# Splitting every weight tile on GpSimd in four pieces of 256 columns instead of, in most stages, one of 1024

## The chip, the cores and the metric

One core of one Trainium2 chip runs the kernel. The metric is the device time of one execution in microseconds (us), median of three runs: 3497.0 us before the change (3496.24 to 3499.75). TensorE does the matrix products, VectorE, ScalarE and GpSimd the elementwise work, and SyncE's queue issues the loads.

## The reference

Two blocks follow each other on 512 latent tokens and 256 context tokens, width 1024, all in fp32. Cut to the shape of the work:

```python
def first_block(x, ctx, ...):          # two layers
    # layer 0: chunk_mlp + differential attention, @ even_w_out; swiglu
    # layer 1: windowed attention with a sink,     @ odd_w_out;  swiglu
    h = h + g1 * y
    h = h + g2 * swiglu(modulate(h, ...), ffn_w_in[l], ffn_w_out[l])
    ...
def second_block(x, ctx_2, ...):       # two layers
    # layer 0: HGRN2 scan in both directions, @ hg_w_out
    # layer 1: MLA attention,                 @ mla_w_out
    x_lat = x_lat + gt_l * _rmsnorm(y_lat, norm_post[i])
```

What matters here is that each of these `@` is a product of a weight matrix that is read once from memory with 512 or 768 tokens.

## The kernel before

Activations lie transposed: channels on the 128 partitions, tokens along the free dimension. T is 768 (latents and context) and LAT is 512 (latents alone, from the middle of layer 1 of the first block on). The work is a row of stages, in this order: even, even_out, ffn_in0, ffn_out0, odd, odd_out, ffn_in1, ffn_out1, hg, hg_out, mla_low, mla, mla_out. Between them stand norms, numbered 0 to 8 (norm 1 is ahead of ffn_in0, norm 3 ahead of ffn_in1, norm 6 after hg_out).

**Every product is made of three.** An fp32 weight tile of 128x1024 is split in a high part (rounded to the type fp32r) and a low part (the rest); the activation is split as well, and TensorE adds high x high, high x low and low x high. For each block of 128 columns of a weight tile it so runs three products over 512 tokens, or six of 384 tokens where there are 768. In the stages that end in `_out` a tile holds eight such blocks; one step k of such a product is four blocks, 12 matmuls over 512 tokens.

**The path of a weight tile.** Weights of most stages come in stream A through the ring `ringA`, with RA = 4 slots. For each tile: SyncE's queue waits on `readA` until TensorE has done with what the slot held (L435), issues the load (L436), GpSimd waits for its landing (L562) and splits it: the function `split` (L547 to L556) writes the high part into the same slot of `ringB_r` (L551, a multiplication by one), waits until that is done (`drain`), and subtracts the high part from the tile in `ringA_r` (L554), after which it raises `splitA`. TensorE waits for `splitA` of that tile (L647 or L784) and reports `readA` at its end. GpSimd takes the tiles strictly in the order of the stream, and its program is nothing but these splits.

**Which stages have how many tiles.** On GpSimd: even 20 (another ring, pieces of 256), even_out 8 (256), ffn_in0 44, ffn_out0 24, odd 12 (256), odd_out 8, ffn_in1 44, ffn_out1 24, hg_out 12, mla_low 4, mla_out 16; in mla it splits 16 gate tiles in pieces of 256 with code of its own (L580 to L589). In hg it does nothing: there VectorE and ScalarE split.

**ffn_in1** (L840 on) is written out for 11 groups of four tiles, slots 0 to 3. Slots 0 and 1 are taken together, eighth by eighth (k = 0 of slot 0, k = 0 of slot 1, k = 1 of slot 0, and so on), so both are reported free only at the end of the pair; then slots 2 and 3 follow one after the other. Before the last eighth of slots 0 and 1 stand 32 small matmuls of another product (L750).

**The `_out` stages** (L762 on) run over two halves of the output, g = 0 and 1. In ffn_out1 the first two tiles of each half serve one step k each, the other ten two. In the second half the last four steps are turned round (for each of the four output blocks, all four steps), so the last two tiles are both needed at the start of this tail. ScalarE (L1711) makes the high part and VectorE (L2269) the low part of the activation for step p, in a ring of four steps, which frees by tiles. VectorE also adds products to the residual (L2287) and sums squares for the next norm (L2336, and L2334 in ffn_out1, 1024 columns). In mla_out GpSimd's second tile waits for VectorE's last work of mla (L564).

Of the kernel before, what the change touches and what calls it, by code (L numbers as in the profile page):

```python
# [15 lines left out]
D = 1024  # L16
# [16 lines left out]
RA, RB, RC = 4, 5, 4  # L33
# [57 lines left out]
def build(nc, streamA, streamB, streamC, x_in, ctx2_in, smalls_in, consts_in, lvl_in, sgu_in, out):  # L91
    with ExitStack() as ctx:
# [5 lines left out]
        def sem(name):  # L98
            if name not in sems:
                sems[name] = ctx.enter_context(nc.semaphore(name))  # L100
            return sems[name]

        def both(name, shape):

            with nc.sbuf_tensor(name, shape, F32) as v:
                pass
            return v, sb(name + "_r", shape, F32R)
# [9 lines left out]
        ringA, ringA_r = both("ringA", [P, RA, D])  # L117
        ringB, ringB_r = both("ringB", [P, RB, D])
# [54 lines left out]
        def readA_after(name, g, k):  # L173
            return RA + START_A[name] + g * COUNT[name][1] + k + 1

        def mla_landed(h, e):

            return 16 * (START_A["mla"] // RA + 1) + (h - e) * 8
# [13 lines left out]
        def gate_high(e):  # L192

            return x_r[:, 4 * e:4 * e + 4, LAT:T]
# [5 lines left out]
        def readB_after(name, g, k):  # L200
            return RB + START_B[name] + g * RB + k + 1

        def landedA_at(name, g, k):
            return 16 * ((START_A[name] + k) // RA + 1) + g * (16 * COUNT[name][1] // RA)
# [7 lines left out]
        def landedB_at(name, g):  # L212
            return 16 * (START_B[name] // RB + 1) + g * 16
# [123 lines left out]
        def high_slot(name, s):  # L337

            return (s + 3) % RA if name == "mla_out" else s
# [204 lines left out]
        @block.gpsimd  # L544
        def _(pool):

            def split(ring, ring_r, slot, high_r, high_slot, done, n=D // 4):  # L547

                parts = [slice(at, at + n) for at in range(0, D, n)]
                for t in parts:  # L550
                    nc.gpsimd.tensor_tensor(high_r[:, high_slot, t], ring[:, slot, t], ones[:, 0:1].broadcast_to([P, n]), ALU.mult)  # L551
                pool.drain()
                for t in parts:
                    last = nc.gpsimd.tensor_tensor(ring_r[:, slot, t], ring[:, slot, t], high_r[:, high_slot, t].bitcast(F32),  # L554
                                                   ALU.subtract)
                last.then_inc(sem(done), 1)  # L556

            def split_A(name):
                with pool.Fori(0, COUNT[name][0]) as g:
                    for k in range(COUNT[name][1]):  # L560
                        s = k % RA
                        pool.wait_ge(landedA[s], landedA_at(name, g, k))  # L562
                        if name == "mla_out" and k == 1:
                            pool.wait_ge(sem("source_ready"), 6)  # L564
                        split(ringA, ringA_r, s, ringB_r, high_slot(name, s), "splitA", D // 4 if name in ("even_out", "odd") else D)

            def split_hg_out():

                pool.sem_inc(sem("splitA"), RA)
                for k in range(RA, COUNT["hg_out"][1]):  # L570
                    pool.wait_ge(landedA[k % RA], landedA_at("hg_out", 0, k))
                    split(ringA, ringA_r, k % RA, ringB_r, k % RA, "splitA", D)
                for k in range(COUNT["hg_out"][1]):
                    pool.wait_ge(landedA[k % RA], landedA_at("hg_out", 1, k))
                    split(ringA, ringA_r, k % RA, ringB_r, k % RA, "splitA", D)

            def split_gates():

                pool.wait_ge(readA, readA_after("mla_low", 0, 3))

                def split_gate(h, e):
                    pool.wait_ge(landedA[2 * e + 1], mla_landed(h, e))
                    tile, low = (r[:, 2 * e + 1, :].rearrange("p (a b) -> p a b", b=CTX) for r in (ringA, ringA_r))
                    for i in range(4):
                        nc.gpsimd.tensor_tensor(gate_high(e)[:, i, :], tile[:, i, :], ones[:, 0:1].broadcast_to([P, CTX]), ALU.mult)  # L585
                    pool.drain()
                    for i in range(4):
                        last = nc.gpsimd.tensor_tensor(low[:, i, :], tile[:, i, :], gate_high(e)[:, i, :].bitcast(F32), ALU.subtract)
                    last.then_inc(sem("splitA"), 1)  # L589

                for e in range(2):
                    split_gate(e, e)
                with pool.Fori(1, HEADS // 2) as g:
                    for e in range(2):
                        pool.wait_ge(sem("ml_qpl"), g * 2 + e)
                        split_gate(g * 2 + e, e)

            def split_B(name):
                with pool.Fori(0, COUNT[name][0]) as g:
                    for s in range(RB):  # L600
                        pool.wait_ge(landedB[s], landedB_at(name, g))

                        pool.wait_ge(readB, readB_after(name, g, s - (RB - RH if s < RB - RH else RH)))
                        split(ringB, ringB_r, s, ringA_r, s % RH, "splitB")

            pool.wait_ge(sem("consts_in"), 16)
            split_B("even")
            pool.wait_ge(sem("ev_exp"), 48)
            split_A("even_out")
            split_A("ffn_in0")  # L610
            split_A("ffn_out0")
            split_A("odd")
            pool.wait_ge(sem("od_p"), 60)
            split_A("odd_out")
            split_A("ffn_in1")
            split_A("ffn_out1")
            pool.wait_ge(sem("hg_free"), HEADS + 1)
            split_hg_out()
            split_A("mla_low")
            split_gates()  # L620
            pool.wait_ge(sem("ml_pl"), 8 * HEADS)
            split_A("mla_out")
# [2406 lines left out]
```

## Time and profile before

| What | Value |
| --- | --- |
| Median of three runs | 3497.0 us |
| Profiled execution, own time | 3502.31 us |
| Its span | 3500.5 us |
| PE busy (matmuls) | 3296.9 us, 94%, 21380 instructions |
| DVE busy | 1896.4 us, 54%, 2950 instructions |
| ACT busy | 1162.6 us, 33%, 1886 instructions |
| POOL busy | 1096.9 us, 31%, 804 instructions |

PE is TensorE's matmuls, PEld its weight loads, DVE is VectorE, ACT ScalarE, POOL GpSimd, SPq SyncE's queue. L551 is line 551 of the kernel. The busy time of an engine is a share of the whole span; the stages differ much in what stands beside TensorE, so it has to be read stage by stage. The time that an instruction takes in the profile can hold a wait inside of it.

### The profile page before, as it was taken

The numbers are of one execution on the slowest core, as the hardware profiler recorded it, in microseconds if no ns is written. First come the engines' busy times: TensorE is split into PE (matmuls) and PEld (weight loads), VectorE is DVE, ScalarE is ACT, GpSimd is POOL, SyncE is SP. The second block draws the span as 40 slices with busy tenths as digits, with TensorE's granted clock in tenths as the row PEclk, the third lists the DMA queues.
The fourth block names the chain that finished last, engine by engine and source line by source line (L and its number), as shares of the span: only waits on it lengthen the run. The fifth ranks groups of instructions, "written<-read, shape, count | busy, mean of one in ns | idle before, by whom it ended". The sixth has DMA issues, their size and how long they took to land.

```text
span 3500.5 us, 54206 instructions
## 1 busy us (share of the span) xinstructions
PE 3296.9 (94%) x21380; PEld 2920.1 (83%) x21380; DVE 1896.4 (54%) x2950; ACT 1162.6 (33%) x1886; POOL 1096.9 (31%) x804
## 2 busy tenths in 40 slices
PE   6998999999999878999999999999999898899988
PEld 5876899999997657777799999999999697788876
DVE  4545520001335666012848878787878664566666
ACT  3444221112223442001243434343343133455542
POOL 3341644545554114677910000000000061212235
PEclk9998999999999988999999999999999997999999
DMA  6222232334221014454321111111110221111112
GB/s 259 85 85 109 94 111 101 133 102 150 81 71 37 13 57 143 155 188 181 108 91 47 48 58 47 52 51 46 43 43 31 103 67 62 41 48 42 42 67 78
DMA packets 83008, 294.69 MB, mean 84 GB/s; under 512 B 8208, under 2 KB 10256, under 8 KB 81936
## 3 DMA queue, kind: packets, MB, share of 16 engines
q1 hardware_dynamic: 76096, 274.30, 22.6%
q10 hardware_dynamic: 6736, 17.83, 1.3%
q8 instruction: 137, 2.24, 0.3%
q14 instruction: 39, 0.32, 0.0%
HBM read 275.32 MB, written 16.78 MB: 83 GB/s over the span
## 4 chain that ended last, share of the span: by engine, by line
PE 75%; DVE 14%; DVEq 4%; ACT 2%; issue 2%; POOL 1%; DMA 1%; POOLq 0%; SPq 0%; ACTq 0%
PE ps L641 33%; PE ps L774 16%; PE ps L1390 4%; PE ps L1428 2%; DVE arena L2576 2%; DVEq L2567 2%; PE ps L750 2%; DVE arena L2566 2%; DVE rstd L2582 2%; DVE arena L2572 2%; DVE arena L2563 1%; PE ps L1040 1%; PE ps L1472 1%; PE ps L1310 1%; PE ps L1296 1%
## 5 line engine op out<-in xcount | busy, mean ns | idle before, releaser
L551 POOL TENSOR_TENSOR ringB_r<-ringA,consts 128x1024 fp32r<-128x1024 f32 (+1 forms) x256 | 406.3, 1596 | 1807.7 <-DMA ringA<-streamA 1608.9
L641 PE MATMUL ps<-x_r,ringA_r 128*128 128x384 f32 (+1 forms) x2616 | 736.5, 350 | 3.3 <-DVE rstd L2582 2.4
L641 PE MATMUL ps<-x_r,ringB_r 128*128 128x384 f32 (+1 forms) x2616 | 725.5, 346 | 14.9 <-DVE a_r L2157 14.9
L641 PEld LDWEIGHTS ps<-x_r,ringB_r 128*128 128x128 f32 x2616 | 476.8, 189 | 43.2 <-issue 25.0
L554 POOL TENSOR_TENSOR ringA_r<-ringA,ringB_r 128x1024 fp32r<-128x1024 f32 (+1 forms) x256 | 502.2, 1972 | 27.9
L641 PEld LDWEIGHTS ps<-x_r,ringA_r 128*128 128x128 f32 x2616 | 467.4, 189 | 30.9 <-DVE rstd L2582 6.0
L774 PE MATMUL ps<-a_r,ringB_r 128*128 128x384 f32 (+1 forms) x1440 | 360.2, 358 | 15.7 <-DVE a_r L2269 10.5
L641 PE MATMUL ps<-a_r,ringA_r 128*128 128x384 f32 x1472 | 374.2, 335 | 0.0
L2346 DVE TENSOR_TENSOR arena<-arena,ps 128x768 f32 (+1 forms) x44 | 36.2, 822 | 585.4 <-PE ps L641 372.4
L641 PE MATMUL ps<-a_r,ringB_r 128*128 128x384 f32 (+1 forms) x1144 | 345.4, 356 | 0.0
L774 PEld LDWEIGHTS ps<-a_r,ringB_r 128*128 128x128 f32 x1440 | 262.5, 190 | 39.7 <-DVE a_r L2269 14.1
L2269 DVE TENSOR_TENSOR a_r<-arena,a_r 128x768 fp32r<-128x768 f32 (+1 forms) x120 | 174.9, 1496 | 185.0 <-ACT a_r L1711 185.0
L641 PEld LDWEIGHTS ps<-a_r,ringA_r 128*128 128x128 f32 x1472 | 265.9, 188 | 0.0
L641 PEld LDWEIGHTS ps<-a_r,ringB_r 128*128 128x128 f32 x1144 | 212.1, 190 | 13.1
L774 PE MATMUL ps<-a_r,ringA_r 128*128 128x384 f32 (+1 forms) x720 | 217.9, 356 | 0.0
L1711 ACT ACTIVATE a_r<-arena 128x768 fp32r<-128x768 f32 (+1 forms) x120 | 83.0, 732 | 278.7 <-PE ps L774 277.3
L1390 PE MATMUL ps<-arena_r 128*128 128x256 f32 (+1 forms) x768 | 141.8, 310 | 4.0 <-ACT arena L2059 2.3
L585 POOL TENSOR_TENSOR x_r<-ringA,consts 128x256 fp32r<-128x256 f32 x64 | 37.3, 615 | 344.0 <-DVE arena_r L2724 285.2
L774 PEld LDWEIGHTS ps<-a_r,ringA_r 128*128 128x128 f32 x720 | 133.4, 190 | 10.3
L774 PE MATMUL ps<-arena_r,ringB_r 128*128 128x384 f32 (+1 forms) x512 | 137.0, 369 | 3.5 <-DVE arena_r L2269 3.5
L2269 DVE TENSOR_TENSOR arena_r<-arena,arena_r 128x768 fp32r<-128x768 f32 (+1 forms) x64 | 100.9, 1613 | 67.4 <-ACT arena_r L1711 67.4
L1390 PEld LDWEIGHTS ps<-arena_r 128*128 128x128 f32 x768 | 119.4, 188 | 14.4 <-ACT arena L2059 3.2
(370 smaller groups left out, 5606.3 us busy)
## 6 DMA issues: line engine op xcount, KB each, us to landing
ringA<-streamA SPq DMA_DIRECT2D x232, 512.0 KB, 3.5
arena<-streamC SPq DMA_DIRECT2D x136, 512.0 KB, 6.7
ringB<-streamB SPq DMA_DIRECT2D x100, 512.0 KB, 3.5
x_scratch<-x ACTq DMA_DIRECT2D x8, 1024.0 KB, 6.3
x<-x_in SPq DMA_DIRECT2D x2, 3072.0 KB, 11.9
x<-x_scratch SPq DMA_DIRECT2D x3, 2048.0 KB, 8.6
a<-streamC SPq DMA_DIRECT2D x8, 512.0 KB, 12.6
x_scratch<-x ACTq DMA_DIRECT2D x2, 1536.0 KB, 7.7
```

What stands on the lines that cost most here:

```text
L551: nc.gpsimd.tensor_tensor(high_r[:, high_slot, t], ring[:, slot, t], ones[:, 0:1].broadcast_to([P, n]), ALU.mult)
L554: last = nc.gpsimd.tensor_tensor(ring_r[:, slot, t], ring[:, slot, t], high_r[:, high_slot, t].bitcast(F32), ALU.subtract)
L641: mm = nc.tensor.matmul(ps[:, bank + half, 0:tn], wk, src[:, k, t], start=k == 0 and i == 0, stop=k == DC - 1 and i == 2)
L750: mm = nc.tensor.matmul(ps[32 * j:32 * j + 32, b, at:at + 256], spad[:, vec, 2 * t + k, :], ring[:, t, k, r * 256:(r + 1) * 256], start=t ...
L774: mm = nc.tensor.matmul(ps[:, 2 * n + half, 0:tn], w, src[:, t], start=k == 0 and i == 0, stop=k == nk - 1 and i == 2)
L1390: mm = nc.tensor.matmul(out, w, src, start=start and i == 0, stop=stop and i == 2, skip_group_check=True)
L1428: mm = nc.tensor.matmul(ps[:, 7, :], w, src[:, k, 0:LAT], start=k == 0 and i == 0, stop=k == DC - 1 and i == 2)
L1711: nc.scalar.activation(out_ring(name, p, chunk.shape[-1])[0], chunk, ACT.Copy).then_inc(sem("out_high"), 1)
L2269: TT(low, chunk, high.bitcast(F32), ALU.subtract).then_inc(sem("out_low"), 1)
L2566: TT(halves(H["ql"][:, p, :], h), halves(B["q"], h), P_queries, ALU.mult).then_inc(sem("hg_lvl"), 1)
L2567: dve.drain()
L2572: TT(S_keys, S_keys, both_ways(P_, 0, T + 2 * h - 1, h, True), ALU.mult)
```

## The change

`split` takes the number of columns of a piece, n, with D // 4 = 256 as its default. The calls that passed D = 1024 now pass nothing. So 176 tiles (44 + 24 + 8 + 44 + 24 + 12 + 4 + 16) take eight instructions instead of two: four multiplications, the drain, four subtractions. The order of tiles, the waits, the one `drain` per tile and the one increment per tile stay.

```diff
-  split(ringA, ringA_r, s, ringB_r, high_slot(name, s), "splitA", D // 4 if name in ("even_out", "odd") else D)
+  split(ringA, ringA_r, s, ringB_r, high_slot(name, s), "splitA")
...
             def split_hg_out():
...
-                    split(ringA, ringA_r, k % RA, ringB_r, k % RA, "splitA", D)
+                    split(ringA, ringA_r, k % RA, ringB_r, k % RA, "splitA")
...
-                    split(ringA, ringA_r, k % RA, ringB_r, k % RA, "splitA", D)
+                    split(ringA, ringA_r, k % RA, ringB_r, k % RA, "splitA")
```

## Rows read from the trace of the kernel before

**Rows 1.** The page: shares of the chain of waits that ended last, by engine

```profile
PE 75%; DVE 14%; DVEq 4%; ACT 2%; issue 2%; POOL 1%; DMA 1%; POOLq 0%; SPq 0%; ACTq 0%
```

**Rows 2.** GpSimd groups: line, shapes xcount | busy us, mean ns | idle

```profile
L554 POOL TENSOR_TENSOR ringA_r<-ringA,ringB_r 128x1024 fp32r<-128x1024 f32 x176 | 437.2, 2484 | 25.0
L551 POOL TENSOR_TENSOR ringB_r<-ringA,consts 128x1024 fp32r<-128x1024 f32 x176 | 355.3, 2019 | 1643.7 <-DMA ringA<-streamA 1502.2 <-DVE arena L2514 102.9 <-DVE ringB_r L2749 37.7
L554 POOL TENSOR_TENSOR ringA_r<-ringA,ringB_r 128x256 fp32r<-128x256 f32 x80 | 65.0, 845 | 2.8
L551 POOL TENSOR_TENSOR ringB_r<-ringA,consts 128x256 fp32r<-128x256 f32 x80 | 50.9, 667 | 164.0 <-DMA ringA<-streamA 106.7 <-ACT arena L1739 57.2
```

**Rows 3.** Timeline, GpSimd, even_out: start us, us, line, form xcount [idle <-releaser]

```profile
369.94 2.33 POOL L551 TENSOR_TENSOR ringB_r<-ringA,consts 128x256 fp32r<-128x256 f32 x4
...
375.20 2.33 POOL L551 TENSOR_TENSOR ringB_r<-ringA,consts 128x256 fp32r<-128x256 f32 x4
...
382.88 3.77 POOL L551 TENSOR_TENSOR ringB_r<-ringA,consts 128x256 fp32r<-128x256 f32 x4 [1.64 <-DMA ringA<-streamA]
```

**Rows 4.** Timeline, GpSimd in ffn_in1

```profile
1562.28 1.90 POOL L551 TENSOR_TENSOR ringB_r<-ringA,consts 128x1024 fp32r<-128x1024 f32 x1 [6.75 <-DMA ringA<-streamA]
...
1566.66 1.90 POOL L551 TENSOR_TENSOR ringB_r<-ringA,consts 128x1024 fp32r<-128x1024 f32 x1
...
1586.81 1.90 POOL L551 TENSOR_TENSOR ringB_r<-ringA,consts 128x1024 fp32r<-128x1024 f32 x1 [6.66 <-DMA ringA<-streamA]
```

**Rows 5.** Timeline, VectorE in even_out and in odd_out

```profile
383.79 2.38 DVE L2269 TENSOR_TENSOR a_r<-arena,a_r 128x768 fp32r<-128x768 f32 x2 [1.73 <-ACT a_r L1711]
...
1319.18 0.69 DVE L2269 TENSOR_TENSOR a_r<-arena,a_r 128x512 fp32r<-128x512 f32 x1 [6.67 <-ACT a_r L1711]
```

**Rows 6.** Waits of TensorE's weight loads: us in total, times, longest us

```profile
PEld ps L829 <- DVE arena_r L2269: 5.1, 4, 3.3
...
PEld ps L641 <- POOL ringA_r L554: 2.4, 8, 0.4
```

**Rows 7.** Timeline, GpSimd in ffn_out1 and mla_out

```profile
1639.58 1.90 POOL L551 TENSOR_TENSOR ringB_r<-ringA,consts 128x1024 fp32r<-128x1024 f32 x1 [10.66 <-DMA ringA<-streamA]
...
1693.86 2.34 POOL L551 TENSOR_TENSOR ringB_r<-ringA,consts 128x1024 fp32r<-128x1024 f32 x1
...
1698.96 2.34 POOL L551 TENSOR_TENSOR ringB_r<-ringA,consts 128x1024 fp32r<-128x1024 f32 x1
...
3388.03 1.89 POOL L551 TENSOR_TENSOR ringB_r<-ringA,consts 128x1024 fp32r<-128x1024 f32 x1 [0.85 <-DVEq L2785]
```

**Rows 8.** Chain of waits, ffn_out1 and mla_out: start us, us, what

```profile
1656.65 59.97 PE ps L774 x264
...
1778.81 0.80 PE ps L774 x3
...
3472.11 10.05 PE ps L774 x42
```

**Rows 9.** Timeline, VectorE: end of odd, norm 3, norm 6

```profile
1284.80 2.23 DVE L2503 TENSOR_SCALAR st<-st 128x2 f32<-128x2 f32 x1
...
1286.94 0.15 DVE L2504 TENSOR_TENSOR st<-smalls,st 128x2 f32<-128x2 f32 x1
...
1298.20 2.33 DVE L2504 TENSOR_TENSOR st<-smalls,st 128x2 f32<-128x2 f32 x1
...
1367.59 2.19 DVE L2219 SCALAR_TENSOR_TENSOR coef<-mod,smalls 128x16 f32<-128x16 f32 x1
...
2911.42 2.61 DVE L2229 TENSOR_TENSOR x<-x,a 128x768 f32<-128x768 f32 x1
```

**Rows 10.** Timeline, TensorE's weight loads late in odd_out

```profile
1349.38 0.50 PEld L774 LDWEIGHTS ps<-a_r,ringB_r 128*128 128x128 f32 x2 [2.77 <-DVE a_r L2269]
...
1352.46 0.50 PEld L774 LDWEIGHTS ps<-a_r,ringB_r 128*128 128x128 f32 x2 [2.16 <-DVE a_r L2269]
```

**Rows 11.** One stretch: us, busy us by engine, granted clock, DMA share, GB/s

```profile
1343.00:1354.00 11.00, 7.22 (x25) 5.08 (x24) 10.72 (x7) 1.78 (x3) 8.49 (x5) 0.78 0.64 218
```

## The prediction

> **What bounds the kernel now.** I read the chain of waits first. TensorE makes 75% of it, VectorE 14% and GpSimd 1% [rows 1]: as it stands, GpSimd almost never comes last. That says what its work costs now, not what more of it would cost, so I then looked at how near it is to coming last. The view of GpSimd's groups shows both shapes of the split: with pieces of 1024 columns the two halves take 2019 and 2484 ns on average, with pieces of 256 they take 667 and 845 ns each, and four of each are needed, 2668 and 3380 ns [rows 2]. These means hold waits inside the instructions, so I went to the timeline for undisturbed tiles. Pieces of 256: from 369.94 to 375.20, 5.26 us from one tile's start to the next one's [rows 3]. One piece of 1024: from 1562.28 to 1566.66, 4.38 us [rows 4]. The change adds 0.88 us to a tile, on 176 tiles; 155 us of GpSimd's time in all, most of it beside TensorE's work. What counts is where TensorE takes tiles faster than GpSimd can give them.
>
> **The resource that the two engines share.** A disturbed tile shows it. At 382.88 the four multiplications took 3.77 us instead of 2.33 while VectorE did two subtractions of 768 columns beside them [rows 3, 5]: +0.72 us each. VectorE's subtraction of 512 columns alone takes 0.69 us [rows 5]. In ffn_out1, with two such per tile and pieces of 1024, GpSimd's tile takes 5.10 us (1693.86 to 1698.96) instead of 4.38 [rows 4, 7]: +0.36 each. It goes the other way too: VectorE's operation on two columns a partition took 2.23 us at 1284.80 and another 2.33 us at 1298.20, where the same line took 0.15 us at 1286.94, and GpSimd was in a piece of 1024 each time [rows 9]. So each waits inside its instruction for the other's, and a piece is how long VectorE can be kept waiting.
>
> The Trainium skill states this, in "SBUF — State Buffer", section "Who interferes with whom": GpSimd and VectorE share one pair of ports, as a lock held for a whole instruction, and a VectorE instruction with two SBUF inputs takes part in it. Taken literally, shorter pieces free VectorE and lose GpSimd nothing but their start costs, and the sum would be that of the gains below alone, a rival; the rows at 382.88 agree that it is a lock, and also show what GpSimd pays.
>
> For pieces of 256 I price VectorE's 512-column subtraction at 0.45 us of GpSimd's time: it takes 0.69 us, and the 768-column one costs 0.72; 256 columns less (at 0.69/512, 1.35 ns each) take off 0.3, and a little is left for the rounding of so rough a rule. Bounds: 0.36, as with long pieces, and 0.72.
>
> **ffn_in1 (44 tiles over 512 tokens), +17 us.** TensorE frees slots 0 and 1 at one moment and wants both again after slots 2 and 3. Between lie the load and GpSimd's splits of 0 and 1, one behind the other. GpSimd's groups start at 1562.28 and 1586.81, 24.53 us apart [rows 4], and TensorE's weight loads already wait for GpSimd in 8 groups, 2.4 us in all, at most 0.4 [rows 6]. So this loop has no slack: two splits longer by 0.88 are 1.76 us per group. Ten groups depend on it (the first finds its tiles ready): 17.6, less a few tenths of slack in the two groups without a wait, 17 us. Bounds: 10 (one split of the two hidden) and 18. The splits of slots 2 and 3 stay hidden: four tiles take 21.0 us of a group of 26.3.
>
> **ffn_out1 (24 tiles), +17.6 us.** TensorE runs 264 matmuls in 59.97 us, 0.227 each [rows 8]: 5.45 us for a tile of 24, half of that for the first two tiles of each half, so 24 tiles take about 120 us. GpSimd now needs 5.10 per tile, 122 us, starts ahead by what its idle time before 1639.58 gives it, and just keeps up. After the change, from its first tile at 1639.58 [rows 7]: 24 x 5.26 = 126.2, plus 42 of VectorE's subtractions x 0.45 = 18.9, plus three sums of 1024 columns at about 1.0 = 3. GpSimd is done at 1787.7. The last tile is wanted when 14 of the last 16 blocks of three matmuls are still to do, 14 x 3 x 0.227 = 9.5: TensorE ends at 1797.2. Now it ends at 1778.81 + 0.80 = 1779.6 [rows 8]. Difference 17.6. VectorE's present stalls at the turn of the halves are in the old time and vanish under the new bound, so I book no gain for them. Bounds with 0.36 and 0.72: 13.8 and 29.
>
> **mla_out (16 tiles), +9.5 us.** The second tile starts at 3388.03 [rows 7], where it waits for VectorE. 15 x 5.26 = 78.9, 30 x 0.45 = 13.5, three small sums 1.3: 3481.7. Then 14 x 3 matmuls at 10.05/42 = 0.239, 10.0: 3491.7, against 3472.11 + 10.05 = 3482.2 now [rows 8]. Bounds: 7 and 18.
>
> **Stages where the added time is covered.** Over 768 tokens TensorE needs about 8.2 us per tile (48 matmuls of 384 columns, at 0.227 x 384/512, an estimate from rows 8), GpSimd 5.26 plus two to three operations of VectorE at 0.72, up to 7.4. That is ffn_in0, ffn_out0, hg_out and mla_low: nothing, and if the cover fails in hg_out's first tiles, where VectorE is busiest, 1 to 2 us. odd_out has only eight tiles and starts with four split ahead; its last tile may be up to 1 us late. even, even_out, odd and the gates of mla are untouched.
>
> **What VectorE gets back, -19 us.** With pieces of 256 it waits for at most one piece of 0.58 to 0.73 us (2.33/4 and (5.26 - 2.33)/4 [rows 3]), half of that or a bit more on average: I take 0.4 instead of up to 2.2.
> - End of odd, while GpSimd splits the four tiles of odd_out: from 1284.80 to 1298.20 stand seven such waits, the first and the last 2.1 and 2.2 us over their own time [rows 9], 10.7 in all. After: about ten (GpSimd is busy 3.5 us longer) x 0.4 = 4. Gain 6.5.
> - odd_out's second half: TensorE's weight loads wait 2.77 and 2.16 us for VectorE's subtractions [rows 10], and the granted clock of that stretch is 0.78, 25 matmuls taking 7.22 us [rows 11] where 25 x 0.227 is 5.7. Together up to 7; gain 5, some being left to the late tile.
> - Norms 3, 6 and 1: first operations blocked, 2.19 us for one on 16 columns, 2.61 for one on 768 that alone needs about 1 [rows 9]. Two to three each on the path: gain 4.5.
> - hg_out's start: TensorE's loads wait 5.1 us for VectorE there [rows 6]; gain 3.
>
> Bounds: 6 (most of the waits replaced by more, shorter ones) and 25 (all gone).
>
> **Sum.** 17 + 17.6 + 9.5 - 19 = +25. The profiled execution took 3502.3 us for its span of 3500.5; after, 3527.4. The median of the runs shown lies 5.3 below that execution, so the forecast is 3522 us.
>
> **Rivals.**
> - GpSimd stays hidden: its pieces are cheaper beside VectorE than I price them, and the wait for slot 1 is overlapped. For it: GpSimd is 1% of the chain [rows 1]. Against: the waits in ffn_in1 [rows 6] and 5.10 us against 5.45. It decides at 5.45 us per tile in ffn_out1, which an undisturbed tile of 5.26 leaves 0.19 for two subtractions. Then only the gains remain: 3478 us, faster. Chance 0.07.
> - VectorE gains nothing, as each operation meets a piece again and the small ones add up. For it: GpSimd's instructions fill its time in the _out stages, so there is always one to wait for. Against: the two 768-column ones at 383.79 took 2.38 together [rows 5]. Then 3541 us. Chance 0.09.
> - TensorE's clock falls at the new stalls. In the stretch with stalls of 2.77 and 2.16 us the granted clock was 0.78 [rows 10, 11], so part of it at the lower of its two levels, 1.2 instead of 2.4 GHz; at 2 to 3 us per group of ffn_in1, +25: 3547. Against: the stall is 1.8 us and 24 us of work surround it. Chance 0.08.
> - Losses at their lower and gains at their upper bounds: 31 - 25, 3503, or a little below: within the measurement. Chance 0.06.
> - That the change does nothing is excluded: the 80 tiles already split in four stand in the trace as pieces of 256 [rows 2].
>
> The forecast's own case has 0.70. What a measurement of this kernel can tell is about 0.2%, 7 us. Faster by more: 0.07; within: 0.06; slower: 0.87 (0.70 + 0.09 + 0.08). The range is the forecast with the bounds of its terms, 3500 to 3548; outside lie the first rival and the ends where several upper bounds meet.
>
> **What would show it.** GpSimd's groups: pieces of 1024 gone, a tile in 5.3 us undisturbed. ffn_in1: groups 26.3 us apart, TensorE waiting for GpSimd 1.8 to 2.1 us in each. ffn_out1: GpSimd without an idle moment at about 6.2 us per tile, TensorE's waits for VectorE there gone and waits for GpSimd in their place, the stage's end 17 us later relative to its start; in mla_out 9 to 10. Odd's end and odd_out shorter by about 11 together, no operation of VectorE there over 1.6 us. I am wrong if GpSimd's tile in ffn_out1 stays under 5.5 us, if groups of ffn_in1 keep 24.5, or if VectorE's operations on the norms' paths still take 2 us.

## The result, and the profile after

The changed kernel takes 3534.1 us (median of 4 runs, 3532.21 to 3535.71), the kernel before, run beside it, 3498.4 us (3496.24 to 3504.56). The ratio is 1.0098, its 95% interval 1.0082 to 1.0114: slower by 35.7 us. The profiled execution took 3533.73 us for a span of 3531.5, 31.0 more than the span of before.

The page of the kernel after: the busy times, and the chain that ended last by engine and by line.

```profile
PE 3301.9 (93%) x21380; PEld 2916.7 (83%) x21380; DVE 1783.0 (50%) x2950; ACT 1162.0 (33%) x1886; POOL 1299.8 (37%) x1860
...
PE 59%; POOL 14%; DVE 12%; issue 5%; DVEq 4%; POOLq 2%; ACT 2%; DMA 1%; SPq 0%; ACTq 0%
```

GpSimd's share of the chain goes from 1% [rows 1] to 14%, and VectorE's from 14% to 12%. GpSimd is busy for 1299.8 us instead of 1096.9: 203 more, of which 155 are its own work in more pieces (176 tiles by 0.88). The other 48 are most likely waits for VectorE inside its instructions, as in the tiles of ffn_out1 below; the sum over all stages was not taken apart. VectorE in turn is busy 113 us less at the same 2950 instructions. So GpSimd now pays more of the conflict of the two engines, and VectorE less. The groups of GpSimd, as in [rows 2]:

```profile
L554 POOL TENSOR_TENSOR ringA_r<-ringA,ringB_r 128x256 fp32r<-128x256 f32 x784 | 605.5, 804 | 27.9
L551 POOL TENSOR_TENSOR ringB_r<-ringA,consts 128x256 fp32r<-128x256 f32 x784 | 508.6, 680 | 1641.5 <-DMA ringA<-streamA 1445.6
```

Where the time went, by the starts of TensorE's stages in the two profiled executions (the growth of each stretch alone, so that the rows add up to the 31.0):

| stretch | after minus before, us |
|---|---|
| up to the gates of odd | +0.3 |
| odd behind its first gate, and odd_out, to norm 3 | -16.1 |
| norm 3 | -0.5 |
| ffn_in1 | +17.7 |
| ffn_out1, to its norm | +23.6 |
| scan layer | +0.2 |
| hg_out and norms 6 and 7 | -5.9 |
| mla_low and attention | -0.6 |
| mla_out, to norm 8 | +12.1 |
| the end | +0.2 |

**ffn_in1.** The timeline of GpSimd in the kernel after, to be read beside [rows 4]. The group of four tiles that starts at 1584.71 is followed by the next at 1610.93, 26.22 us later (24.53 before). What ends GpSimd's idle time is still the load.

```profile
1584.71 2.33 POOL L551 TENSOR_TENSOR ringB_r<-ringA,consts 128x256 fp32r<-128x256 f32 x4 [4.09 <-DMA ringA<-streamA]
...
1610.93 2.33 POOL L551 TENSOR_TENSOR ringB_r<-ringA,consts 128x256 fp32r<-128x256 f32 x4 [5.18 <-DMA ringA<-streamA]
```

**ffn_out1.** First GpSimd in the kernel after, a tile every 6.15 us (5.10 in [rows 7]), then VectorE's subtraction in the same stage, first of before and then of after (line, shapes xcount | busy us, mean ns | idle).

```profile
1694.64 3.23 POOL L551 TENSOR_TENSOR ringB_r<-ringA,consts 128x256 fp32r<-128x256 f32 x4
...
1700.79 3.23 POOL L551 TENSOR_TENSOR ringB_r<-ringA,consts 128x256 fp32r<-128x256 f32 x4
```

```profile
L2269 DVE TENSOR_TENSOR a_r<-arena,a_r 128x512 fp32r<-128x512 f32 x44 | 85.7, 1992 | 27.0 <-ACT a_r L1711 27.0
```

```profile
L2269 DVE TENSOR_TENSOR a_r<-arena,a_r 128x512 fp32r<-128x512 f32 x44 | 40.6, 958 | 88.8 <-ACT a_r L1711 88.8
```

The same 44 subtractions take 958 ns on average instead of 1992, and VectorE then stands idle for three times as long: it got back 45 us in this one stage, and none of them shortens the stage. The four multiplications of GpSimd take 3.23 us instead of the undisturbed 2.33 [rows 3].

Who TensorE waits for in the whole kernel after (us in total, times, longest us):

```profile
PEld ps L641 <- POOL ringA_r L554: 29.6, 12, 5.0
PE ps L774 <- POOL ringA_r L554: 26.7, 22, 4.5
```

And the end of ffn_out1, from the chain of waits of the kernel after (start us, us, what). Beside [rows 8] the reader is to see two things: GpSimd's last subtractions end at 1788.68, and the 39 matmul records (one record is one matmul in the profile) behind them take 10.59 us, 0.272 each, where the same 39 took 9.14 before.

```profile
1786.58 2.10 POOL ringA_r L554 x3
1788.68 0.14 issue
1788.81 10.59 PE ps L774 x39
1799.40 1.68 PE ps L708 x16
1801.08 0.79 PE ps L774 x3
```

TensorE's weight loads at the same place show why they are long: behind a wait of 4.87 us a pair of loads takes 0.76 us and a single one 0.33; further down it is 0.42 and 0.19 again.

```profile
1783.72 0.19 PEld L774 LDWEIGHTS ps<-a_r,ringA_r 128*128 128x128 f32 x1
1788.78 0.50 PEld L774 LDWEIGHTS ps<-a_r,ringB_r 128*128 128x128 f32 x2 [4.87 <-issue]
1789.38 0.33 PEld L774 LDWEIGHTS ps<-a_r,ringA_r 128*128 128x128 f32 x1
1789.81 0.76 PEld L774 LDWEIGHTS ps<-a_r,ringB_r 128*128 128x128 f32 x2
...
1791.94 0.20 PEld L774 LDWEIGHTS ps<-a_r,ringA_r 128*128 128x128 f32 x1
1792.18 0.42 PEld L774 LDWEIGHTS ps<-a_r,ringB_r 128*128 128x128 f32 x2
```

The granted clock of the two tails (windows of the kernel after; columns as in [rows 11]) is 0.84 and 0.81, so part of each ran at 1.2 instead of 2.4 GHz.

```profile
1788.00:1804.00 16.00, 15.19 (x71) 13.16 (x72) 7.63 (x8) 5.65 (x8) 0.67 (x1) 0.84 0.19 47
...
3500.00:3514.00 14.00, 13.24 (x54) 10.82 (x54) 2.08 (x3) 4.30 (x8) 0.62 (x1) 0.81 0.00 0
```

**mla_out** repeats it: GpSimd is done at 3500.63, and the 42 records of [rows 8] take 12.15 us instead of 10.05.

```profile
3499.26 1.37 POOL ringA_r L554 x2
3500.63 0.14 issue
3500.76 12.15 PE ps L774 x42
```

**The gains.** VectorE at the end of odd in the kernel after; beside [rows 9], where operations on one or two columns took 2.2 and 2.3 us, the longest such one takes 0.71.

```profile
1282.62 0.71 DVE L2504 TENSOR_TENSOR st<-smalls,st 128x2 f32<-128x2 f32 x1
...
1285.65 0.56 DVE L2510 TENSOR_TENSOR st<-st 128x1 f32<-128x1 f32 x1
...
1288.39 0.65 DVE L2501 SCALAR_TENSOR_TENSOR st<-st,smalls 128x2 f32<-128x2 f32 x1
```

### The profile page after: what moved, and what is told of

Its sections match the earlier page's. It is cut to its first block, busy times and chain, and to the rows that moved or that the text cites. A ratio compares the mean times of both kernels' runs of the same rounds, so it can differ in the third digit from the quotient of the medians.

```text
span 3531.5 us, 55262 instructions
## 1 busy us (share of the span) xinstructions
PE 3301.9 (93%) x21380; PEld 2916.7 (83%) x21380; DVE 1783.0 (50%) x2950; ACT 1162.0 (33%) x1886; POOL 1299.8 (37%) x1860
## 4 chain that ended last, share of the span: by engine, by line
PE 59%; POOL 14%; DVE 12%; issue 5%; DVEq 4%; POOLq 2%; ACT 2%; DMA 1%; SPq 0%; ACTq 0%
PE ps L641 26%; PE ps L774 9%; POOL ringB_r L551 7%; POOL ringA_r L554 6%; PE ps L1390 4%; PE ps L1428 2%; DVE arena L2576 2%; POOLq L552 2%; DVEq L2567 2%; DVE arena L2566 2%; DVE rstd L2582 2%; DVE arena L2572 2%; PE ps L1040 1%; PE ps L750 1%; DVE arena L2563 1%
## 5 line engine op out<-in xcount | busy, mean ns | idle before, releaser
L551 POOL TENSOR_TENSOR ringB_r<-ringA,consts 128x256 fp32r<-128x256 f32 x784 | 508.6, 680 | 1641.5 <-DMA ringA<-streamA 1445.6
L554 POOL TENSOR_TENSOR ringA_r<-ringA,ringB_r 128x256 fp32r<-128x256 f32 x784 | 605.5, 804 | 27.9
L2269 DVE TENSOR_TENSOR a_r<-arena,a_r 128x768 fp32r<-128x768 f32 (+1 forms) x120 | 122.1, 1053 | 255.1 <-ACT a_r L1711 255.0
L641 PEld LDWEIGHTS ps<-a_r,ringB_r 128*128 128x128 f32 x1144 | 211.7, 190 | 13.2
L1390 PEld LDWEIGHTS ps<-arena_r 128*128 128x128 f32 x768 | 119.5, 188 | 14.4 <-ACT arena L2059 3.2
L2269 DVE TENSOR_TENSOR arena_r<-arena,arena_r 128x768 fp32r<-128x768 f32 (+1 forms) x64 | 73.2, 1169 | 103.9 <-ACT arena_r L1711 103.9
## 6 DMA issues: line engine op xcount, KB each, us to landing
x<-x_in SPq DMA_DIRECT2D x2, 3072.0 KB, 12.1
```

Source lines behind the costliest of these rows:

```text
L641: mm = nc.tensor.matmul(ps[:, bank + half, 0:tn], wk, src[:, k, t], start=k == 0 and i == 0, stop=k == DC - 1 and i == 2)
L1390: mm = nc.tensor.matmul(out, w, src, start=start and i == 0, stop=stop and i == 2, skip_group_check=True)
L2269: TT(low, chunk, high.bitcast(F32), ALU.subtract).then_inc(sem("out_low"), 1)
```

## The experiments

Each was timed beside the kernel before. Where a stage is given, it is the growth of that stage against the profiled execution of before, taken as in the table above. e5 to e9 are one execution each, and so is the kernel before beside e5 to e8 (3498.9 us), so their stages tell more than their totals.

**e1 and e2: the losing stages one by one.** The line of the split, first for e1, then for e2:

```
-  "splitA", D // 4 if name in ("even_out", "odd") else D)
+  "splitA", D // 4 if name in ("even_out", "odd", "ffn_in1") else D)
```
```
+  "splitA", D // 4 if name in ("even_out", "odd", "ffn_out1", "mla_out") else D)
```

> Only the 44 tiles of ffn_in1 are split in four. Theory (the loop readA - load - two splits - TensorE has no slack): groups 26.2 us apart instead of 24.5, TensorE waiting 1.8 us for GpSimd in each of ten, +17.7 us in that stage; the first four tiles fall beside odd_out's tail and norm 3, where VectorE gets about 4 us back. Net +12 to +17 us. Rival (the stage's share of the loss is a matter of GpSimd's total time, which has room there, and the loss sits in the _out stages): within 5 us of before.

> Only the 24 tiles of ffn_out1 and the 16 of mla_out are split in four. Theory (there 5.26 us per tile plus two subtractions of VectorE at 0.45 exceed the 5.45 us that TensorE needs): 6.15 us per tile, ffn_out1 about 23 us longer, mla_out about 12 us, the part beyond GpSimd's own lateness being a tail at TensorE's lower clock after a wait of nearly 5 us for the last tile. Net +33 to +37 us. Rival (the tails are not slower, the rest of the difference lies elsewhere): +27 us.

Measured for e1: 3515.0 against 3499.5 us, ratio 1.0043 (1.0027 to 1.0059), +15.5. The stage ffn_in1 grew by 20.2: most of its groups stood 26.1 to 26.2 us apart and two of them 27.5 and 27.7. Measured for e2: 3537.8, ratio 1.0109 (1.0084 to 1.0133), +38.2, with ffn_out1 +24.2 and mla_out +11.8. The interval of e2 begins at +29 us, above the +27 of its rival. The stages lose about what the whole change loses in them, without the other stages' help.

**e3: the rest.** Four pieces in ffn_in0, ffn_out0, odd_out, mla_low and hg_out, one piece in ffn_in1, ffn_out1 and mla_out.

```
+  "splitA", D // 4 if name in ("even_out", "odd", "ffn_in0", "ffn_out0", "odd_out", "mla_low") else D)
-  split(ringA, ringA_r, k % RA, ringB_r, k % RA, "splitA", D)     # hg_out, both places
+  split(ringA, ringA_r, k % RA, ringB_r, k % RA, "splitA")
```

> All other stages are split in four (ffn_in0, ffn_out0, odd_out, hg_out, mla_low); ffn_in1, ffn_out1 and mla_out stay whole. Theory (short pieces free VectorE where it stands on the path, and GpSimd's time is covered): end of odd 11 us shorter, odd_out 2 to 3, hg_out 3 to 4, norm 6 about 2, net -17 to -22 us, faster than both kernels. Rival (VectorE only changes many short waits for few long ones, and the gain in odd is an effect of something else): within 5 us of before.

> The same kernel as e3_rest (four pieces in ffn_in0, ffn_out0, odd_out, hg_out and mla_low; one piece as before in ffn_in1, ffn_out1 and mla_out), timed again in five rounds beside the next kernel. Theory: 12 to 18 us below the kernel before again (ratio 0.995 to 0.9965). Rival (part of the first gain was the disturbance of one series): within 5 us of the kernel before.

Measured: 3484.7 us against 3499.5, ratio 0.9958 (0.9946 to 0.9970); and again, 3486.7 against 3499.8, 0.9967 (0.9956 to 0.9978). So the gain is real, 13 to 15 us, though less than the 17 to 22 first expected, and this kernel beats both kernels of the case. The medians of e1, e2 and e3 are off the kernel before by +15.5, +38.2 and -14.8, and the sum, +38.9, is 3 above the +35.7 of the whole, which is less than the three intervals leave open: no effect of one part on another shows.

**e4: two pieces of 512.** `D // 2` wherever it was `D`.

> Every tile that was whole is split in two pieces of 512 columns. Theory (one more start costs about 0.3 us per tile, VectorE waits for half as long): an undisturbed tile 4.7 us, ffn_in1 +6 us, ffn_out1 +8 to +12, mla_out +0 to +2, and 10 to 14 us gained at odd, odd_out, hg_out and the norms: -2 to +8 us in all. Rival (the loss grows with the columns' shortness only below 512, so the gains are nearly free): -10 us or less.

Measured: 3503.8, ratio 1.0011 (1.0002 to 1.0021), +4.3. In the profile ffn_in1 grew by 5.3, ffn_out1 by 5.2 (8 to 12 were expected) and mla_out by 1.8: 12.3 us, a quarter of the 53.4 that four pieces cost in these stages. The gains, taken against other executions as in the next section, are about 10 us, two thirds of those of four pieces. Two pieces still don't pay when the cut is made everywhere. At the end of ffn_out1 TensorE's loads waited 3.91 us for the last tile, and the 39 records behind that took 10.74 us, where they took 9.14 before.

```profile
1766.75 0.30 PEld L774 LDWEIGHTS ps<-a_r,ringB_r 128*128 128x128 f32 x2 [3.91 <-issue]
```

**e5 and e6: which splits of ffn_in1 count.** Four pieces for slots 2 and 3 alone (e5), for slots 0 and 1 alone (e6).

```
+  "splitA", D // 4 if name in ("even_out", "odd") or name == "ffn_in1" and s > 1 else D)
+  "splitA", D // 4 if name in ("even_out", "odd") or name == "ffn_in1" and s < 2 else D)
```

> The kernel before with only the tiles of slots 2 and 3 of ffn_in1 split in four (22 of 44). Theory (only the splits of slots 0 and 1 stand in the loop, those of 2 and 3 are covered): groups still 24.5 us apart, the stage within 1 us of before. Rival (the stage pays for GpSimd's total time): half of the stage's loss, 25.4 us per group, +9 us.

> The other half: only slots 0 and 1 of ffn_in1 in four. Theory: groups 26.2 us apart, TensorE waiting 1.8 us for GpSimd in each, the whole loss of the stage, +17 to +20 us. Rival: 25.4 us per group, +9 us.

Measured: 3500.8 and 3513.9 us, the kernel before 3498.9. The timeline of GpSimd, e5 first: its groups start at 1392.02 and 1416.46, 24.44 apart, and the long splits (1402.26, 1407.51) lie between. In e6 the group that starts at 1410.63 is followed by one at 1436.92, 26.29 later.

```profile
1392.02 1.89 POOL L551 TENSOR_TENSOR ringB_r<-ringA,consts 128x1024 fp32r<-128x1024 f32 x1 [13.08 <-DMA ringA<-streamA]
...
1402.26 2.33 POOL L551 TENSOR_TENSOR ringB_r<-ringA,consts 128x256 fp32r<-128x256 f32 x4 [1.44 <-DMA ringA<-streamA]
...
1416.46 1.89 POOL L551 TENSOR_TENSOR ringB_r<-ringA,consts 128x1024 fp32r<-128x1024 f32 x1 [3.68 <-DMA ringA<-streamA]
```

```profile
1410.63 2.33 POOL L551 TENSOR_TENSOR ringB_r<-ringA,consts 128x256 fp32r<-128x256 f32 x4 [6.88 <-DMA ringA<-streamA]
...
1436.92 1.19 POOL L551 TENSOR_TENSOR ringB_r<-ringA,consts 128x256 fp32r<-128x256 f32 x2 [7.03 <-DMA ringA<-streamA]
```

The stage grew by 1.2 in e5 and by 17.6 in e6. The same 22 longer splits cost nothing in one pair of slots and all of the loss in the other. That is the prediction's reading of the loop: both splits of slots 0 and 1 in series, 2 x 0.88 a group.

**e7 and e8: the stage without the conflict.** In ffn_out1 and mla_out VectorE's subtraction of the low part is replaced by writing zeros to the same place (so the low parts are left out of these two products). e7 is the kernel before with this, e8 the kernel after.

```
+  if name in ("ffn_out1", "mla_out"):
+      nc.vector.memset(low.bitcast(F32), 0.0).then_inc(sem("out_low"), 1)
+      return
   TT(low, chunk, high.bitcast(F32), ALU.subtract).then_inc(sem("out_low"), 1)
```

> The kernel before, with VectorE writing zeros for the low part of the activation in ffn_out1 and mla_out instead of subtracting (this part of the computation is left out; the writes, their order and their signals stay, but they read nothing). The control for the next run. Theory (only instructions that read two operands here hold GpSimd back): GpSimd's tile in ffn_out1 4.4 us instead of 5.1, TensorE's stall at the turn of the halves 3 to 5 us shorter, -3 to -6 us in all. Rival (GpSimd is held back by any work of VectorE): tile still 5.1 us.

> The changed kernel with the same zeros in place of the low parts in ffn_out1 and mla_out. Theory (the loss there is 5.26 us of pieces plus 0.9 us of VectorE's subtractions per tile, against TensorE's 5.45): tile 5.3 us, ffn_out1 at most 3 us and mla_out at most 1 us longer than in the kernel before, in place of 22 and 12; the whole 30 to 35 us faster than the changed kernel, -6 to 0 us against before. Rival (short pieces alone make GpSimd too slow, whatever VectorE does): tile above 5.7 us, and at least half of the 34 us stays.

Measured: 3487.0 us for e7, 12 below the kernel before where 3 to 6 were expected, and 3502.5 for e8, 32 below the kernel after and 3.6 above the one before, where 0 to 6 below were expected. GpSimd in ffn_out1, first in e7, then in e8:

```profile
1649.73 1.89 POOL L551 TENSOR_TENSOR ringB_r<-ringA,consts 128x1024 fp32r<-128x1024 f32 x1
...
1654.11 1.90 POOL L551 TENSOR_TENSOR ringB_r<-ringA,consts 128x1024 fp32r<-128x1024 f32 x1
```

```profile
1684.41 2.33 POOL L551 TENSOR_TENSOR ringB_r<-ringA,consts 128x256 fp32r<-128x256 f32 x4
1686.88 2.82 POOL L554 TENSOR_TENSOR ringA_r<-ringA,ringB_r 128x256 fp32r<-128x256 f32 x4
1689.66 2.33 POOL L551 TENSOR_TENSOR ringB_r<-ringA,consts 128x256 fp32r<-128x256 f32 x4
```

A tile takes 4.38 us in e7 and 5.25 in e8, its undisturbed time in either form, though VectorE writes as many columns as before (in 485 ns a piece, on average). So each of the two subtractions costs GpSimd (6.15 - 5.25)/2 = 0.45 us beside short pieces, and (5.10 - 4.38)/2 = 0.36 beside long ones. ffn_out1 grew by 3.4 instead of 23.6, and mla_out by nothing instead of 12.1, so some 20 and all 12 go with the subtractions.

The kernel before is a lenient measure for e8, because it still has VectorE's stalls. Against e7, which differs from e8 by the pieces alone, e8 is 15.5 us slower, and its ffn_out1 is 9.4 us longer (3.4 + 6.0): at 5.25 us a tile GpSimd is so near to TensorE's 5.45 that TensorE's loads still waited 2.80 us for the last tile. In e7 ffn_out1 is 6.0 us shorter than before: TensorE's waits for the subtraction at the turn of the halves are gone. Its profile is 15.4 us below the profiled execution of before, and another 6.2 of that lie in the end of odd and in odd_out, which the edit doesn't touch. They are within what executions of the same code differ by there; the next section comes back to them.

**e9: the tail of mla_out.** The kernel after, and the last four tiles of mla_out one after the other rather than interleaved.

```
-  tail = 0 if g == 0 else 4
+  tail = 0 if g == 0 or name == "mla_out" else 4
```

> The kernel after, with one edit: in mla_out the second half of the output takes the last four tiles one after the other as the first half does, rather than four blocks of output over all four tiles at once. In the kernel after TensorE came to the last tile 4.87 us early, and the 42 matmul records behind that wait took 12.15 us (0.289 each against 0.239 in the kernel before), the granted clock of that stretch 0.81. The work of the last four tiles is the same; what moves is how much of it stands behind the last tile: one tile's share, some 24 records. Theory (the long wait takes the clock down, and the slow start of the tail is its price): with no wait over 1 us ahead of the last tile the records behind it take 0.24 us each, about 5.7 us in all, the loads keep 0.42 and 0.19 us instead of 0.76 and 0.33, and the granted clock of the 14 us behind the last tile is over 0.9. The residual and the norm of this half then lie bare behind the matmuls, which gives back about 4, so the whole is 1 to 4 us below the kernel after. Rival (the records of the tail are slow by their place, because ScalarE and VectorE work beside them, whatever the wait was): they stay near 0.29 each, the clock near 0.8, and the whole is at or above the kernel after.

Measured: 3529.2 us, 4.9 below the median of the kernel after, which other series gave, and 4.5 below its profiled execution. TensorE's loads at the last two tiles:

```profile
3493.70 0.30 PEld L774 LDWEIGHTS ps<-arena_r,ringB_r 128*128 128x128 f32 x2 [0.73 <-issue]
...
3499.85 0.30 PEld L774 LDWEIGHTS ps<-arena_r,ringB_r 128*128 128x128 f32 x2 [0.73 <-issue]
3500.19 0.19 PEld L774 LDWEIGHTS ps<-arena_r,ringA_r 128*128 128x128 f32 x1
3500.43 0.42 PEld L774 LDWEIGHTS ps<-arena_r,ringB_r 128*128 128x128 f32 x2
...
3505.09 0.19 PEld L774 LDWEIGHTS ps<-arena_r,ringA_r 128*128 128x128 f32 x1
```

The single wait of 4.87 us has become waits of 0.73 in front of each of the last tiles, and the loads are short from the first one on: the last ends at 3505.3, 5.5 us behind GpSimd's last split (3499.74). The granted clock from that split to the end of the matmuls is 1.00:

```profile
3499.80:3505.30 5.50, 5.42 (x23) 4.43 (x24) 0.69 (x1) 1.64 (x4) 0.00 (x0) 1.00 0.00 0
```

The same late GpSimd, without the long wait, leaves TensorE at 2.4 GHz until its work is done. The residual and norm now stand behind it, as expected, so that of the 6.6 us less in the tail 3.8 are left at norm 8. In ffn_out1 of the same run, where the tail is as it was, the wait is there and the 39 records behind it took 11.83 us.

**e10: four pieces for a few tiles.** e3 with one more edit, four pieces for tiles 1 to 4 of ffn_out1's second half.

```
+  split(ringA, ringA_r, k % RA, ringB_r, k % RA, "splitA", D // 4 if g == 1 and 1 <= k <= 4 else D)
```

> e3_rest with one more edit: of ffn_out1, the four tiles 1 to 4 of the second half are also split in four pieces. In e3_rest and in the kernel before TensorE waits 1.6 and 3.0 us there, at the turn of the halves, for VectorE's low parts (L2269), which run beside whole splits. Theory (in four pieces GpSimd pays and VectorE does not, also for a few tiles): the two waits fall by 2 to 4 us together and GpSimd's 4 times 0.9 to 1.8 us more are covered by its lead of one ring of tiles; 2 to 4 us below the same kernel without the edit. Rival (a lead of GpSimd that is as thin as in the kernel after): TensorE waits for splits behind tile 4, and the time is 2 to 6 us above it.

Measured: 3486.6 us, ratio 0.9966 (0.9954 to 0.9978), the same as e3_again to 0.1 us. Both expectations miss. The waits of TensorE's loads there, e3_again first:

```profile
1717.57 0.30 PEld L774 LDWEIGHTS ps<-a_r,ringB_r 128*128 128x128 f32 x2 [2.03 <-DVE a_r L2269]
1723.16 0.30 PEld L774 LDWEIGHTS ps<-a_r,ringB_r 128*128 128x128 f32 x2 [2.96 <-DVE a_r L2269]
```

```profile
1703.21 0.30 PEld L781 LDWEIGHTS ps<-a_r,ringB_r 128*128 128x128 f32 x2 [0.77 <-issue]
1709.93 0.30 PEld L781 LDWEIGHTS ps<-a_r,ringB_r 128*128 128x128 f32 x2 [1.41 <-issue]
1718.90 0.30 PEld L781 LDWEIGHTS ps<-a_r,ringB_r 128*128 128x128 f32 x2 [3.64 <-DVE a_r L2276]
```

5.0 us of waits for VectorE became 5.8 us of waits, two for GpSimd's slower tiles and a later one for VectorE. In this one profile ffn_out1 is nevertheless 2.0 us shorter than in e3_again, but 1.5 of that were there after its first 24 matmuls, ahead of the edited tiles. Moving the conflict within a stage in which both engines are needed all the time moved the stall, and the medians show nothing won.

## Why the prediction was right, and where it was off

It forecast 3522 us, 25 above the kernel before; 3534 was measured, 36 above, inside its range. The mechanism is the one it named: GpSimd has no slack in ffn_in1, ffn_out1 and mla_out, and what VectorE gets back elsewhere is smaller. Step by step:

- **The tile, +0.88 us, and 0.45 per subtraction of 512 columns.** Held. 5.25 us undisturbed (e8) and 6.15 disturbed, so 0.45, taken between the bounds 0.36 and 0.72. That it hit so closely is luck: the rule given for it makes 0.72 - 0.35 = 0.37, and the rest was rounding up. The tiles follow the sum to the end: allowing for the stage's own start, GpSimd was to be done with ffn_out1 at 1788.8 and was at 1788.7; with mla_out at 3501.0, and was at 3500.6. The Trainium skill ("SBUF — State Buffer", "Who interferes with whom") says that a VectorE instruction with at most one SBUF input, outside its two-port modes, leaves GpSimd alone. e7 and e8 agree: the memset of 512 columns, which reads nothing, cost GpSimd no time that shows (5.25 against 5.26 us in short pieces, 4.38 against 4.38 in long ones). The prediction said that by this page's rule the gains alone would be left. That doesn't follow: the start costs, 0.88 us a tile, need no conflict, and the two splits in series in ffn_in1 would still have cost their 17 us.
- **ffn_in1, +17.** 17.7, by groups 26.2 us apart, as forecast. e5 and e6 show the reason given for it.
- **ffn_out1, +17.6.** The step that failed: 23.6. What it mis-sized is the tail behind GpSimd's last tile, for which it took 14 x 3 x 0.227 = 9.5 us. It took 13.2 (1788.67 to 1801.87). 1.7 of the difference are 16 matmuls for the sums (L708), which stand inside the tail and were in the old end of 1779.6 but left out of the new one: a plain omission. 1.7 more (10.59 us less 39 x 0.227 = 8.9) are the records themselves, and 1.45 of it the lower clock behind the wait of 4.87 us: the 39 took 9.14 before. Another 3.0 follow in the next matmuls (from 1801.87 to the 42 of L1333 took 7.5 us, before 4.5). This second slow spell is also at the lower clock (granted 0.54, the first row below; 1.00 in the kernel before, the second row). But e1, where TensorE did not wait for GpSimd in ffn_out1, has it too, and so have e2, e7 and e8; the kernel before, e3, e3_again, e4, e5, e6, e9 and e10 don't. Its cause is open.

```profile
1801.87:1809.37 7.50, 7.50 (x41) 7.50 (x40) 2.41 (x5) 0.84 (x2) 0.00 (x0) 0.54 0.82 253
```

```profile
1779.60:1784.14 4.54, 4.54 (x41) 4.43 (x40) 2.40 (x5) 0.84 (x2) 0.00 (x0) 1.00 0.76 179
```

- **mla_out, +9.5.** 12.1, and 2.1 of the 2.6 missing are again the clock: 12.15 us for 42 records that took 10.05. e9 shows that this is the price of the long wait and not of the place, though in one execution, and in mla_out alone: for ffn_out1 it is taken over from there. The prediction had a fall of the clock among its rivals, but in ffn_in1, at waits of 1.8 us. There it didn't come in this run; it came where one wait was 4.87 us long. The tail puts the work that is left behind a single wait for a split, so 16 tiles' lateness beyond what TensorE can use up shows as one gap.
- **The gains, -19.** The profile shows 22, but it flatters them. In the end of odd and odd_out, six executions of kernels whose code there is that of before (before, e1, e2, e5, e6, e7) lie 0 to 8.0 us below the profiled one of before, 4.0 on average; six with four pieces in odd_out (after, e3, e8, e9, e3_again, e10) lie 11.2 to 16.5 below, 14.4 on average. The gain there is 10.4, forecast 11.5. For hg_out and norms 6 and 7, the same comparison gives 5 us (6.2 less 1.0): about 4 in hg_out, forecast 3, and little over 1 in the norms. Norms 3 and 1 show nothing: VectorE's operation on 16 columns in norm 3 took 0.14 us instead of 2.19 [rows 9], but norm 3 is 0.1 us shorter by the same comparison, and ffn_in0, behind norm 1, starts 0.7 us later. So the term of 4.5 for the norms is the one that was mis-sized. About 15.6 in all, 3 less than forecast, and e3 agrees with 13 to 15 on the median. Taking VectorE's share of the waits at "0.4 us each" was right in odd (single operations at most 0.6 above their own 0.15); that the gains reach TensorE in full was too hopeful.
- **What adds up.** The forecast was 11 short of the medians: 6 in ffn_out1, 3 in mla_out, 3 in gains and under 1 in ffn_in1 make some 12, and the remaining 1 to 2 is within what executions differ by.
- **The rivals.** GpSimd hidden: excluded by 6.15 us per tile against the 5.45 from which it decides. VectorE gains nothing: excluded by e3. The clock in ffn_in1: no fall, at waits of 1.6 to 2.2 us of TensorE's loads per group (granted clock 1.00 over 260 us of the stage, the first row below). But it fell in one group of e1, behind a wait of 2.76 us, and in one group of e9, behind a wait of 2.19 us, with 0.94 over the group each time (the second and third rows; the group of e9 took 27.94 us instead of 26.2). The rival's mechanism was there, in one group of ten and in two executions. The combination that ends within the measurement: the losses were above the forecast's, not at their lower bounds.

```profile
1380.00:1640.00 260.00, 244.54 (x1318) 191.38 (x1317) 25.45 (x50) 21.72 (x41) 200.96 (x313) 1.00 0.45 163
```

```profile
1440.00:1467.00 27.00, 24.68 (x129) 19.18 (x128) 1.45 (x3) 1.58 (x3) 19.93 (x32) 0.94 0.36 133
```

```profile
1556.82:1584.76 27.94, 26.18 (x133) 20.38 (x132) 7.96 (x11) 1.58 (x3) 21.72 (x32) 0.94 0.41 150
```

## What to carry to other kernels

When two engines block one another inside their instructions, the size of a piece decides who pays more: the engine with the short pieces. So cut the work of the one that has slack, stage by stage, and leave it whole where it feeds the bottleneck: here four pieces in all other stages gave 13 to 15 us, won at the end of odd, in odd_out and in hg_out, and in the three stages without slack they cost over 50. A share of 1% in the chain of waits says nothing of slack: compare the time per tile of producer and consumer in each stage, and include what the other engine's instructions add. And when a producer becomes the bound, look at what the consumer has left to do behind the last tile: one long wait there (3.91 to 4.87 us here) costs its length and then the slow clock behind it, and the matmuls for other purposes that stand in the tail count too.

## What the runs showed of the hardware

- Behind the long wait at the end of ffn_out1 the matmuls ran in part at 1.2 GHz and cost 1.5 to 2.7 us more: 10.59, 11.45 and 11.83 us for the 39 records in after, e2 and e9, where the loads had waited 4.86 or 4.87 us, and 10.74 in e4 (3.91 us), against 9.14 in before and 9.12 in e8, where they had waited 2.80. The same work of mla_out, with a wait of 0.73 us in front of each of the last tiles, kept 2.4 GHz (e9). The length of a single wait doesn't decide it alone: a wait of 2.19 us in ffn_in1 was followed by the lower clock in e9, and one of 3.64 us in the middle of ffn_out1 was not in e10 (granted clock 1.00 from 1718 to 1730).
- VectorE's memset didn't hold up GpSimd. Its subtraction of 512 columns, 0.69 us on its own, cost GpSimd 0.36 us beside pieces of 1024 (rows 4 and 7, and e7) and 0.45 beside pieces of 256 (e8).
- Single executions of one kernel differ by up to 8 us in a stage that an edit doesn't touch (odd to odd_out), so a stage's difference of a few us between two profiles needs more profiles, not only medians of the whole.
